# High parts first in every weight unit of a three-pass fp32 trunk: the order of TensorE's matmuls

## The chip, the cores and the metric

One NeuronCore of a Trainium2 chip (trn2) runs the whole kernel. The metric is the device time of one execution in microseconds (us).

## What is computed

A trunk of two layers on 256 tokens of width 1024, in float32:

```
h = x
h = h + recurrent_block(rms_norm(h))   # in projection 1024 -> 2048, conv of 4 taps, RG-LRU gates and scan, out projection
h = h + swiglu(rms_norm(h))            # dense: 1024 -> 2 x 3584 -> 1024
h = h + conformer_conv(rms_norm(h))    # pointwise 1024 -> 2048, GLU, 31 taps, layer norm, silu, pointwise 1024 -> 1024
h = h + moe_swiglu(rms_norm(h))        # 8 experts of the same width as the dense block, 2 per token
out = rms_norm(h)
```

Each weight matrix product is made to nearly full float32 accuracy out of three passes on rounded operands (fp32r). With w = w_hi + w_lo and x = x_hi + x_lo, it is x_hi w_lo + x_lo w_hi + x_hi w_hi.

## The kernel before

**Weight units.** All weights come as 404 units of 1 MB (512 rows by 512 columns, held as 128 partitions by 2048). SyncE loads them in a fixed order into `raw`, 6 slots (`load`, L265; a slot is free when the `w_lo` of the unit six earlier is made, L270). ScalarE rounds a unit to `w_hi` (`split_hi`, L454 to L460; it needs the landing and, of the three slots of `w_hi`, one that TensorE is done with, semaphore `units_used`). VectorE subtracts and gives `w_lo` (`split_lo`, L866 to L871), counted by `lo_ready`; ScalarE's part is counted by `hi_ready`. Units 0 to 13 belong to the recurrent block, 14 to 55 to the dense block, 56 to 67 to the convolution block, 68 to 403 to the experts.

**Activations** are split in the same way: `xt_hi`/`xt_lo` by `norm_hi` (L480, ScalarE) and `norm_lo` (L889, VectorE) from the transposed normed tokens in PSUM, 8 pieces of 128 channels each; `xc_hi`/`xc_lo` and `z_hi`/`z_lo` for the two output projections; `ht_hi`/`ht_lo` for the hidden values before a down projection; `xe_hi`/`xe_lo` for an expert's tokens.

**TensorE** takes the units in order. The three passes stand in one helper and follow one another for each 128 rows k:

```
(sh, sl), (mh, ml) = stat, mov
nc.tensor.matmul(dst, sh, ml, start=start, stop=False, skip_group_check=loose)
nc.tensor.matmul(dst, sl, mh, start=False, stop=False, skip_group_check=loose)
return nc.tensor.matmul(dst, sh, mh, start=False, stop=stop, skip_group_check=loose)
```

(L1468 to L1470). So a unit's first matmul waits for `lo_ready`, and for the remainder of the tokens where these are fresh. Callers: `channel_major` (L1483: weights stationary, 256 tokens moving, 48 matmuls a unit), `token_major` (L1502, L1580 and L1691), `ffn_project` and `ffn_down` (L1594, L1615: two token tiles of 128, 24 matmuls a unit), `last_down` (L1640), and for the experts, which take 128 gathered tokens each, `gate_or_up` and `down` (L1721, L1736: 12 matmuls of 512 columns a unit). `head_gate` (L1550) uses `passes` too.

**An expert step** is one block of 512 hidden channels: gate projection (2 units) into bank 0, transposes of the last step's hidden values (`turn`, L1732), up projection (2 units) into bank 1, down projection of the last step (2 units) into banks 4 and 5. ScalarE makes silu and `ht_hi`, VectorE `hid` (L1254) and `ht_lo` (L1258). In the first two steps VectorE also makes `pick` (L1236) and the row numbers (`find_rows`, L1275), each in its place in VectorE's queue among the splits. The last expert's result is put in place by matmuls (`scatter_last`, L1825), the first two of them between the third and fourth k of the last unit; VectorE adds it (L1338).

**PSUM.** `TURN_BANKS` (L68) says where the normed tokens are transposed. The recurrent output projection leaves its sums in banks 4 to 7, the transposes before the dense block stand in banks 0, 2, 1, 3, and the dense projection writes banks 0 to 3. In the convolution block gates go to banks 0 to 3 and values to 4 to 7; the tap matmuls (L1679) use 0 to 3; mean and variance 4 and 5.

Of the kernel before, what the change touches and what calls it, by code (L numbers as in the profile page):

```python
# [25 lines left out]
ALU = mybir.AluOpType  # L26
# [11 lines left out]
NE = 8  # L38
# [29 lines left out]
TURN_BANKS = ((0, 1, 2, 3), (0, 2, 1, 3), (0, 1, 2, 3))  # L68
# [12 lines left out]
def build(nc, A, out):  # L81
    ctx = ExitStack()
    with ctx:
# [358 lines left out]
        def _(act):  # L442
# [189 lines left out]
            for g in range(2):  # L632

                act.wait_ge(units_used, U_PW1 + 4 * g + 2)
                for i in range(4):
                    if g:
                        act.wait_ge(c_u, i + 1)
                    nc.scalar.activation(sig[:, i, :], ps[:, i, 0:SEQ], ACT.Sigmoid,
                                         bias=colv[:, 4 * g + i, V_PW + 1:V_PW + 2]).then_inc(c_sig, 1)
                for u in range(U_PW1 + 4 + 4 * g, U_PW1 + 8 + 2 * g):  # L640
                    split_hi(u)
# [215 lines left out]
        def _(dve):  # L857
# [231 lines left out]
            def glu(g):  # L1089

                dve.wait_ge(units_used, U_PW1 + 4 * g + 4)
                for i in range(4):
# [3 lines left out]
                        out=upad[:, k, DW_TAPS - 1:], in0=ps[:, 4 + i, 0:SEQ],  # L1096
# [20 lines left out]
            def join_taps(ks):  # L1117
                for k in ks:
                    dve.wait_ge(dve_step, tap_done[k])
                    dve.wait_ge(diag_used, sum(PE_TAPS[n // 4] for n in range(k + 1)))  # L1120
                    nc.vector.tensor_tensor(dw[:, k, :], dw[:, k, :], ps[:, k % 4, 0:SEQ], ALU.add).then_inc(dw_done, 1)
# [342 lines left out]
        def _(pe):  # L1464
# [18 lines left out]
            def channel_major(u0, banks, xt, fresh=None):  # L1483


                for kh in range(2):
                    u = u0 + kh
                    pe.wait_ge(lo_ready, u + 1)
                    q = u % PARTS
                    for nt in range(4):  # L1490
                        for k in range(4):
                            if fresh is not None and nt == 0:
                                pe.wait_ge(xt_lo_ready, fresh + max(4 * kh + k + 1, 2))
                            elif fresh is not None and kh == 0 and k == 0:
                                pe.wait_ge(xt_lo_ready, fresh + 2 * nt + 2)
                            c = slice(k * NC + nt * P, k * NC + nt * P + P)
                            ins = passes(ps[:, banks + nt, 0:SEQ], (w_hi[:, q, c], w_lo[:, q, c]),
                                         (xt[0][:, 4 * kh + k, :], xt[1][:, 4 * kh + k, :]),
                                         start=(kh == 0 and k == 0), stop=(kh == 1 and k == 3))
                    ins.then_inc(units_used, 1)  # L1500

            def token_major(u0, zt, bank, ready, by_tile=False):  # L1502


                for kh in range(2):
                    if not by_tile:
                        pe.wait_ge(ready, kh + 1)
                    for c in range(2):
                        u = u0 + 2 * kh + c
                        pe.wait_ge(lo_ready, u + 1)  # L1510
                        q = u % PARTS
                        for t in range(TT):
                            for k in range(4):
                                if by_tile and c == 0 and t == 0:
                                    pe.wait_ge(ready, 4 * kh + k + 1)
                                s = slice(t * P, (t + 1) * P)
                                ins = passes(ps[:, bank + 2 * t + c, :], (zt[0][:, 4 * kh + k, s], zt[1][:, 4 * kh + k, s]),
                                             (w_hi[:, q, k * NC:(k + 1) * NC], w_lo[:, q, k * NC:(k + 1) * NC]),
                                             start=(kh == 0 and k == 0), stop=(kh == 1 and k == 3))
# [60 lines left out]
            token_major(U_OUT, (xc_hi, xc_lo), 4, z_lo_r, by_tile=True)  # L1580
# [9 lines left out]

            def project(dst, xt_k, q, k, start, stop, loose):
                return passes(dst, xt_k, (w_hi[:, q, k * NC:(k + 1) * NC], w_lo[:, q, k * NC:(k + 1) * NC]), start, stop, loose)

            def ffn_project(side, base, rounds=0, fresh=False):  # L1594

                for kh in range(2):
                    if fresh:
                        pe.wait_ge(xt_lo_ready, KT + 4 * (kh + 1))
                    pe.wait_ge(lo_ready, base + kh + 1 + RAW * rounds)
                    for t in range(TT):  # L1600
                        s = slice(t * P, (t + 1) * P)
                        for k in range(4):
                            kk = 4 * kh + k
                            ins = project(ps[:, 2 * t + side, :], (xt_hi[:, kk, s], xt_lo[:, kk, s]), (base + kh) % PARTS, k,
                                          start=(kk == 0), stop=(kk == KT - 1), loose=False)
# [8 lines left out]

            def ffn_down(j, base, rounds=0, first=False):  # L1615
                for c in range(2):
                    pe.wait_ge(lo_ready, base + c + 1 + RAW * rounds)
                    for t in range(TT):
                        if c == 0:
                            pe.wait_ge(f_htlo, TT * j + t + 1)  # L1620
                        for k in range(4):
                            ins = project(ps[:, 4 + 2 * t + c, :], (ht_hi[:, t, k, :], ht_lo[:, t, k, :]), (base + c) % PARTS, k,
                                          start=(first and k == 0), stop=False, loose=True)
# [16 lines left out]
            def last_down(t, c):  # L1640
                pe.wait_ge(lo_ready, U_PW1 - 1 + c)
                if c == 0:
                    pe.wait_ge(f_htlo, TT * (NB - 1) + t + 1)
                for k in range(4):
                    ins = project(ps[:, 4 + 2 * t + c, :], (ht_hi[:, t, k, :], ht_lo[:, t, k, :]), (U_PW1 - 2 + c) % PARTS, k,
                                  start=False, stop=False, loose=True)
                return ins
# [336 lines left out]
```

## Time and profile before

| | |
|---|---|
| three runs | 1498.22 us median (1495.94 to 1498.63) |
| profiled execution, its own time | 1494.53 us |
| its span in the trace | 1492.6 us |
| mean granted TensorE clock | 0.997 |
| TensorE busy (matmuls) | 1457.5 us, 98% |
| VectorE busy | 1159.7 us, 78% |
| ScalarE busy | 985.0 us, 66% |
| GpSimd busy | 60.1 us, 4% |
| weight units, DMA to landing (median) | expert gate and up 7.5 us, expert down 7.3 us |
| read from HBM | 432.24 MB |

The span goes from the first to the last instruction of the program, the own time adds what lies around it. A matmul's duration in the trace overlaps that of the next one, so the pace is read from start to start. PE is TensorE's matmuls, PEld its weight loads, ACT ScalarE, DVE VectorE, POOL GpSimd. "idle before, released by" tells what ended an engine's idle time. ps is PSUM.

### The profile page before, as it was taken

To read this page: it belongs to the slowest core of one execution; us is meant where nothing else is said; L and a number is where in the kernel's file an instruction comes from. 1 tells how busy PE (TensorE), PEld (TensorE's weight loads), DVE (VectorE), ACT (ScalarE), POOL (GpSimd) and SP (SyncE) were. 2 spreads that over 40 slices of the span, in tenths; PEclk is the share of its full clock that TensorE was granted. 3 is DMA by queue.
4 is the path that set the end of the run, shared out by engine and by line. 5 is a ranking of instruction groups with operands and counts; after the bars stand their busy time and mean duration, and the time that the engine had idled before them with its cause. 6 is when DMAs were issued, how large, how long until landed. Compare 5 with 4: busy or idle time off the path is not lost.

```text
span 1492.6 us, 19381 instructions
## 1 busy us (share of the span) xinstructions
PE 1457.5 (98%) x6921; PEld 1199.7 (80%) x6921; DVE 1159.7 (78%) x928; ACT 985.0 (66%) x858; POOL 60.1 (4%) x75
## 2 busy tenths in 40 slices
PE   7999999999999999999999999999999999999996
PEld 7978888878987778888888888888888888888874
DVE  6784544445895788888888888888888888888896
ACT  6854343434685667777777777777777777777774
POOL 3200000000000100000000000000000000001000
PEclk9999999999999999999999999999999999999998
DMA  9555555554402599999999999999999999999992
GB/s 317 169 187 195 182 188 178 192 173 156 167 14 68 201 330 372 346 386 381 357 374 386 362 357 388 378 340 391 385 350 383 376 355 368 387 373 358 391 386 104
DMA packets 219382, 438.55 MB, mean 294 GB/s; under 512 B 7966, under 2 KB 10014, under 8 KB 219344
## 3 DMA queue, kind: packets, MB, share of 16 engines
q1 hardware_dynamic: 214912, 425.75, 79.5%
q0 software_dynamic: 2896, 10.49, 1.7%
q10 hardware_dynamic: 1536, 1.80, 0.4%
q8 instruction: 24, 0.39, 0.1%
q14 instruction: 14, 0.11, 0.0%
HBM read 432.24 MB, written 5.77 MB: 293 GB/s over the span
## 4 chain that ended last, share of the span: by engine, by line
PE 93%; ACT 3%; DVE 2%; issue 1%; DMA 1%; POOL 0%; DVEq 0%; SPq 0%; ACTq 0%
PE ps L1468 29%; PE ps L1470 29%; PE ps L1469 29%; PE ps L1679 3%; PE ps L1588 2%; ACT w_hi L460 1%; DVE w_lo L870 1%; DMA raw<-in_rec_w_in 1%; PE ps L1772 0%; PE ps L1526 0%; PE ps L1688 0%; PE ps L1752 0%; PE ps L1683 0%; DVE xt_lo L892 0%; ACT rg L556 0%
## 5 line engine op out<-in xcount | busy, mean ns | idle before, releaser
L870 DVE TENSOR_TENSOR w_lo<-raw,w_hi 128x2048 fp32r<-128x2048 f32 x404 | 921.0, 2290 | 248.8 <-ACT w_hi L460 248.6
L460 ACT ACTIVATE w_hi<-raw 128x2048 fp32r<-128x2048 f32 x404 | 773.9, 1919 | 337.2 <-PE ps L1470 333.2
L1468 PE MATMUL ps<-w_lo,xe_hi 128*128 128x512 f32 x896 | 359.9, 402 | 1.5 <-DVE w_lo L870 1.5
L1469 PE MATMUL ps<-w_hi,xe_lo 128*128 128x512 f32 x896 | 353.4, 394 | 0.0
L1470 PE MATMUL ps<-w_hi,xe_hi 128*128 128x512 f32 x896 | 353.4, 394 | 0.0
L1468 PE MATMUL ps<-w_lo,ht_hi 128*128 128x512 f32 x560 | 221.2, 395 | 2.6 <-DVE ht_lo L1258 1.4
L1470 PE MATMUL ps<-w_hi,ht_hi 128*128 128x512 f32 x560 | 221.5, 395 | 0.0
L1469 PE MATMUL ps<-w_hi,ht_lo 128*128 128x512 f32 x560 | 221.1, 395 | 0.0
L1468 PEld LDWEIGHTS ps<-w_lo,xe_hi 128*128 128x128 f32 x896 | 168.9, 189 | 42.1 <-DVE w_lo L870 5.5
L1470 PEld LDWEIGHTS ps<-w_hi,xe_hi 128*128 128x128 f32 x896 | 168.7, 188 | 39.5
L1469 PEld LDWEIGHTS ps<-w_hi,xe_lo 128*128 128x128 f32 x896 | 168.9, 189 | 36.5
L1468 PEld LDWEIGHTS ps<-w_lo,ht_hi 128*128 128x128 f32 x560 | 105.4, 188 | 28.2 <-DVE ht_lo L1258 1.6
L1470 PEld LDWEIGHTS ps<-w_hi,ht_hi 128*128 128x128 f32 x560 | 105.4, 188 | 24.8
L1469 PEld LDWEIGHTS ps<-w_hi,ht_lo 128*128 128x128 f32 x560 | 105.4, 188 | 24.6
L1468 PE MATMUL ps<-w_lo,xt_hi 128*128 128x512 f32 x224 | 89.0, 397 | 0.9 <-DVE xt_lo L892 0.9
L1470 PE MATMUL ps<-w_hi,xt_hi 128*128 128x512 f32 x224 | 88.4, 395 | 0.0
L1469 PE MATMUL ps<-w_hi,xt_lo 128*128 128x512 f32 x224 | 88.4, 394 | 0.0
L1468 PE MATMUL ps<-xt_lo,w_hi 128*128 128x256 f32 x256 | 72.3, 282 | 5.1 <-DVE xt_lo L892 4.0
L1469 PE MATMUL ps<-xt_hi,w_lo 128*128 128x256 f32 x256 | 72.0, 281 | 0.0
L1470 PE MATMUL ps<-xt_hi,w_hi 128*128 128x256 f32 x256 | 72.0, 281 | 0.0
L700 ACT ACTIVATE sil<-ps 128x512 f32<-128x512 f32 x56 | 33.4, 597 | 47.8 <-PE ps L1470 47.8
L1468 PEld LDWEIGHTS ps<-xt_lo,w_hi 128*128 128x128 f32 x256 | 48.2, 188 | 5.7 <-issue 5.7
(235 smaller groups left out, 1178.9 us busy)
## 6 DMA issues: line engine op xcount, KB each, us to landing
raw<-in_moe_w_gate_up SPq DMA_DIRECT2D x224, 1024.0 KB, 7.5
raw<-in_moe_w_down SPq DMA_DIRECT2D x112, 1024.0 KB, 7.3
raw<-in_ffn_w_gate_up SPq DMA_DIRECT2D x28, 1024.0 KB, 5.0
raw<-in_ffn_w_down SPq DMA_DIRECT2D x14, 1024.0 KB, 4.9
raw<-in_cnv_w_pw SPq DMA_DIRECT2D x12, 1024.0 KB, 5.1
raw<-in_rec_w_in SPq DMA_DIRECT2D x8, 1024.0 KB, 11.2
raw<-in_rec_w_out SPq DMA_DIRECT2D x4, 1024.0 KB, 5.0
y_rows<-normed_f POOLq DMA_DIRECT2D x7, 512.0 KB, 7.0
```

Of the source, the lines that this page charges most:

```text
L460: nc.scalar.activation(w_hi[:, part, :], raw[:, slot_n, :], ACT.Copy).then_inc(hi_ready, 1)
L700: nc.scalar.activation(sil[:, 0, :], ps[:, 0, :], ACT.Silu).then_inc(m_sil, 1)
L870: nc.vector.tensor_tensor(w_lo[:, part, :], raw[:, slot_n, :], w_hi[:, part, :].bitcast(F32), ALU.subtract).then_inc(lo_ready, 1)
L1468: nc.tensor.matmul(dst, sh, ml, start=start, stop=False, skip_group_check=loose)
L1469: nc.tensor.matmul(dst, sl, mh, start=False, stop=False, skip_group_check=loose)
L1470: return nc.tensor.matmul(dst, sh, mh, start=False, stop=stop, skip_group_check=loose)
L1588: ins = nc.tensor.transpose(dst[:, q * P:(q + 1) * P], src[:, q * P:(q + 1) * P], ident[:])
L1679: nc.tensor.matmul(ps[:, k % 4, 0:SEQ], diag[:, n % 4, :], upad[:, k, i:i + SEQ], start=(i == 0), stop=(i == PE_TAPS[k // 4] - 1)).then_in ...
```

## The change

In each unit all x_hi w_hi matmuls come first, behind `hi_ready` and the high part of the tokens; then all x_lo w_hi, behind the tokens' remainder; then all x_hi w_lo, behind `lo_ready`. For experts and dense block two helpers do it:

```diff
+            def hi_part(dst, x, q, start=False, loose=True):
+
+                for k in range(4):
+                    nc.tensor.matmul(dst, x[k], w_hi[:, q, k * NC:(k + 1) * NC], start=(start and k == 0), stop=False,
+                                     skip_group_check=loose)
+
+            def lo_part(dst, x, q, stop=False, loose=True):
+
+                for k in range(4):
+                    ins = nc.tensor.matmul(dst, x[k], w_lo[:, q, k * NC:(k + 1) * NC], start=False, stop=(stop and k == 3),
+                                           skip_group_check=loose)
+                return ins
...
                 def gate_or_up(bank, base, rounds=0, tokens=None):
                     for kh in range(2):
+                        q = (base + kh) % PARTS
+                        hi, lo = ([x[:, 4 * kh + k, :] for k in range(4)] for x in (xe_hi, xe_lo))
+                        if tokens is not None:
+                            pe.wait_ge(xe_hi_r, tokens + kh)
+                        pe.wait_ge(hi_ready, base + kh + 1 + RAW * rounds)
+                        hi_part(ps[:, bank, :], hi, q, start=(kh == 0), loose=False)
                         if tokens is not None:
                             pe.wait_ge(xe_lo_r, tokens + kh)
-                        q = weights(base + kh, rounds)
-                        for k in range(4):
-                            kk = 4 * kh + k
-                            ins = project(ps[:, bank, :], (xe_hi[:, kk, :], xe_lo[:, kk, :]), q, k,
-                                          start=(kk == 0), stop=(kk == KT - 1), loose=False)
-                        ins.then_inc(units_used, 1)
+                        hi_part(ps[:, bank, :], lo, q, loose=False)
+                        pe.wait_ge(lo_ready, base + kh + 1 + RAW * rounds)
+                        lo_part(ps[:, bank, :], hi, q, stop=(kh == 1), loose=False).then_inc(units_used, 1)
...
+                def down_half(s, c, base, rounds=0, fresh=False):
+                    q = (base + c) % PARTS
+                    pe.wait_ge(hi_ready, base + c + 1 + RAW * rounds)
+                    if c == 0:
+                        pe.wait_ge(m_hthi, 1 + s)
+                    hi_part(ps[:, 4 + c, :], hidden_tiles(ht_hi, 0), q, start=fresh)
+                    if c == 0:
+                        pe.wait_ge(m_htlo, 1 + s)
+                    hi_part(ps[:, 4 + c, :], hidden_tiles(ht_lo, 0), q)
+                    pe.wait_ge(lo_ready, base + c + 1 + RAW * rounds)
+                    return lo_part(ps[:, 4 + c, :], hidden_tiles(ht_hi, 0), q)
```

`ffn_project`, `ffn_down` and `last_down` are rewritten in the same way, each phase over both token tiles before the next (`last_down`: one tile). `channel_major` goes over its four 128-column blocks and 4 k in each phase. `token_major` goes k by k over both token tiles in the first two phases, so the bank changes at every matmul there:

```diff
+                        pe.wait_ge(hi_ready, u + 1)
+                        for k in range(4):
+                            if c == 0:
+                                pe.wait_ge(ready_hi, 4 * kh + k + 1)
+                            for t in range(TT):
+                                part(0, w_hi, t, k, first=(k == 0))
+                        for k in range(4):
+                            if c == 0:
+                                pe.wait_ge(ready_lo, 4 * kh + k + 1)
+                            for t in range(TT):
+                                part(1, w_hi, t, k)
                         pe.wait_ge(lo_ready, u + 1)
-                        q = u % PARTS
                         for t in range(TT):
                             for k in range(4):
...
+                                ins = part(0, w_lo, t, k, last=(k == 3))
                         ins.then_inc(units_used, 1)
```

The last unit is no longer cut for the placement:

```diff
-                last_down(0, range(4)).then_inc(units_used, 1)
-                last_down(1, range(3))
+                down_half(NE * NB - 1, 0, last).then_inc(units_used, 1)
+                down_half(NE * NB - 1, 1, last).then_inc(units_used, 1)
                 pe.wait_ge(place_r, 1)
                 scatter_last(0)
-                last_down(1, range(3, 4)).then_inc(units_used, 1)
                 scatter_last(1)
```

VectorE makes the first token remainders before the first weight remainder:

```diff
-            split_lo(0)
             dve.wait_ge(colv_ready, 1)
             norm_lo(0, V_MIX)
+            split_lo(0)
             split_lo(1)
```

PSUM sides are swapped, and the mean waits for the tile that is joined out of its bank:

```diff
-TURN_BANKS = ((0, 1, 2, 3), (0, 2, 1, 3), (0, 1, 2, 3))
+TURN_BANKS = ((0, 1, 2, 3), (4, 6, 5, 7), (0, 1, 2, 3))
...
-                channel_major(U_PW1 + 4 * g, 0, xt, fresh=None if g else 2 * KT)
+                channel_major(U_PW1 + 4 * g, 4, xt, fresh=None if g else 2 * KT)
...
-                channel_major(U_PW1 + 4 * g + 2, 4, xt)
+                channel_major(U_PW1 + 4 * g + 2, 0, xt)
...
-                    nc.tensor.matmul(ps[:, k % 4, 0:SEQ], diag[:, n % 4, :], upad[:, k, i:i + SEQ],
+                    nc.tensor.matmul(ps[:, 4 + k % 4, 0:SEQ], diag[:, n % 4, :], upad[:, k, i:i + SEQ],
...
+            pe.wait_ge(dw_done, 5)
             for k in range(KT):
```

with the readers of these banks (L638, L1095, L1121) moved alike. `head_gate` keeps its passes. The number of matmuls, weight loads, splits and DMAs does not change.

## Rows read from the trace of the kernel before

**Rows 1.** Busy time by stretch: us, busy (count) by engine, clock, DMA share, GB/s.

```profile
540.00:1460.00 920.00, 919.98 (x4098) 745.48 (x4098) 798.27 (x460) 673.89 (x447) 27.91 (x17) 1.00 1.02 372
350.00:396.00 46.00, 45.76 (x385) 45.79 (x386) 32.24 (x50) 21.96 (x25) 0.00 (x0) 1.00 0.47 161
```

**Rows 2.** Who TensorE waited for: us, times, longest.

```profile
PE ps L1468 <- DVE w_lo L870: 3.0, 3, 1.5
PE ps L1763 <- DVE pick L1236: 1.9, 1, 1.9
```

**Rows 3.** Groups by line and form: busy, mean ns | idle before, releasers.

```profile
L870 DVE TENSOR_TENSOR w_lo<-raw,w_hi 128x2048 fp32r<-128x2048 f32 x404 | 921.0, 2290 | 248.8 <-ACT w_hi L460 248.6
L460 ACT ACTIVATE w_hi<-raw 128x2048 fp32r<-128x2048 f32 x404 | 773.9, 1919 | 337.2 <-PE ps L1470 333.2 <-DMA raw<-in_rec_w_in 1.8 <-DMA raw<-in_moe_w_gate_up 1.6
```

**Rows 4.** Timeline, TensorE, expert stretch: start us, us, instructions.

```profile
619.66 0.40 PE L1470 MATMUL ps<-w_hi,ht_hi 128*128 128x512 f32 x1
619.99 0.50 PE L1468 MATMUL ps<-w_lo,xe_hi 128*128 128x512 f32 x1
...
637.02 0.40 PE L1470 MATMUL ps<-w_hi,ht_hi 128*128 128x512 f32 x1
637.26 0.40 PE L1468 MATMUL ps<-w_lo,xe_hi 128*128 128x512 f32 x1
637.49 0.39 PE L1469 MATMUL ps<-w_hi,xe_lo 128*128 128x512 f32 x1
```

**Rows 5.** Timeline, the start: ScalarE, VectorE, TensorE.

```profile
12.03 3.03 ACT L485 ACTIVATE xt_hi<-ps,colv 128x256 fp32r<-128x256 f32 x8
...
14.25 3.22 DVE L892 SCALAR_TENSOR_TENSOR xt_lo<-ps,colv,xt_hi 128x256 fp32r<-128x256 f32 x8
...
15.26 0.36 PE L1468 MATMUL ps<-xt_lo,w_hi 128*128 128x256 f32 x1 [2.69 <-DVE xt_lo L892]
```

**Rows 6.** Timeline, entry to the dense block, then its last down projection.

```profile
98.92 3.03 ACT L485 ACTIVATE xt_hi<-ps,colv 128x256 fp32r<-128x256 f32 x8 [4.39 <-PE ps L1479]
...
101.51 0.50 PE L1468 MATMUL ps<-w_lo,xt_hi 128*128 128x512 f32 x1 [0.93 <-DVE xt_lo L892]
...
331.89 1.25 ACT L598 ACTIVATE ht_hi<-ps 128x512 fp32r<-128x512 f32 x2 [5.13 <-PE ps L1588]
...
333.36 0.47 PE L1468 MATMUL ps<-w_lo,ht_hi 128*128 128x512 f32 x1 [0.85 <-DVE ht_lo L1040]
```

**Rows 7.** Timeline, entry to the convolution block.

```profile
348.34 3.03 ACT L485 ACTIVATE xt_hi<-ps,colv 128x256 fp32r<-128x256 f32 x8 [2.11 <-PE ps L1658]
...
350.24 0.36 PE L1468 MATMUL ps<-xt_lo,w_hi 128*128 128x256 f32 x1 [1.34 <-DVE xt_lo L892]
```

**Rows 8.** Timeline, second pointwise projection, fourth tile.

```profile
462.23 0.42 ACT L664 ACTIVATE z_hi<-act_c 128x256 fp32r<-128x256 f32 x1
...
463.16 0.50 PE L1468 MATMUL ps<-w_lo,z_hi 128*128 128x512 f32 x1
```

**Rows 9.** Timeline, third step of the first expert: ScalarE, TensorE.

```profile
525.70 1.92 ACT L460 ACTIVATE w_hi<-raw 128x2048 fp32r<-128x2048 f32 x1 [0.82 <-PE ps L1470]
...
530.85 0.40 PE L1470 MATMUL ps<-w_hi,ht_hi 128*128 128x512 f32 x1
532.76 0.51 PE L1468 MATMUL ps<-w_lo,xe_hi 128*128 128x512 f32 x1 [1.52 <-DVE w_lo L870]
```

**Rows 10.** Timeline, the end: ScalarE, TensorE, VectorE, TensorE.

```profile
1470.98 0.60 ACT L704 ACTIVATE ht_hi<-ps 128x512 fp32r<-128x512 f32 x1 [4.03 <-PE ps L1588]
...
1472.36 0.51 PE L1468 MATMUL ps<-w_lo,ht_hi 128*128 128x512 f32 x1 [1.41 <-DVE ht_lo L1258]
...
1478.69 0.75 DVE L1338 SCALAR_TENSOR_TENSOR res<-ps,gate,res 128x512 f32<-128x512 f32 x1 [1.93 <-PE ps L1829]
1480.41 0.69 DVE L1333 TENSOR_TENSOR ye_lo<-ps,ye_hi 128x512 fp32r<-128x512 f32 x1 [0.97 <-ACT ye_hi L762]
...
1481.16 0.50 PE L1829 MATMUL ps<-ye_hi,place_e 128*128 128x512 f32 x1 [1.41 <-DVE ye_lo L1333]
```

More of the change, by code:

```diff
@@ L1481, in turn_tokens, with channel_major, part @@
                         ins.then_inc(done, 1)
-            def channel_major(u0, banks, xt, fresh=None):
+            def channel_major(u0, banks, xt, fresh=None, apart=True):
                 for kh in range(2):
                     u = u0 + kh
-                    pe.wait_ge(lo_ready, u + 1)
                     q = u % PARTS
+                    def part(weight, token, nt, k, first=False, last=False):
+                        c = slice(k * NC + nt * P, k * NC + nt * P + P)
+                        return nc.tensor.matmul(ps[:, banks + nt, 0:SEQ], weight[:, q, c], xt[token][:, 4 * kh + k, :],
+                                                start=(first and kh == 0), stop=(last and kh == 1))
+                    pe.wait_ge(hi_ready, u + 1)
                     for nt in range(4):
@@ L1492, in channel_major @@
                             if fresh is not None and nt == 0:
[L1493 to L1499, printed above, removed]
+                                pe.wait_ge(xt_hi_ready, fresh + 4 * kh + k + 1)
@@ new lines, in channel_major @@
+                            part(w_hi, 0, nt, k, first=(k == 0))
+                    for nt in range(4):
+                        for k in range(4):
+                            if fresh is not None and nt == 0:
+                                pe.wait_ge(xt_lo_ready, fresh + 4 * kh + k + 1)
+                            part(w_hi, 1, nt, k)
+                    pe.wait_ge(lo_ready, u + 1)
+                    for nt in range(4):
+                        for k in range(4):
+                            ins = part(w_lo, 0, nt, k, last=(k == 3))
@@ L1500, in channel_major, with token_major, part @@
                     ins.then_inc(units_used, 1)
-            def token_major(u0, zt, bank, ready, by_tile=False):
+            def token_major(u0, zt, bank, ready_hi, ready_lo):
                 for kh in range(2):
-                    if not by_tile:
-                        pe.wait_ge(ready, kh + 1)
                     for c in range(2):
                         u = u0 + 2 * kh + c
+                        q = u % PARTS
+                        def part(token, weight, t, k, first=False, last=False):
+                            return nc.tensor.matmul(ps[:, bank + 2 * t + c, :], zt[token][:, 4 * kh + k, t * P:(t + 1) * P],
+                                                    weight[:, q, k * NC:(k + 1) * NC],
+                                                    start=(first and kh == 0), stop=(last and kh == 1))
+                        pe.wait_ge(hi_ready, u + 1)
+                        for k in range(4):
[8 more added lines that the diff above has]
+                                part(1, w_hi, t, k)
@@ L1579, in _ @@
             pe.wait_ge(y_out, 1)
[L1580 removed]
+            token_major(U_OUT, (xc_hi, xc_lo), 4, z_hi_r, z_lo_r)
             pe.wait_ge(y_out, 2)
@@ L1620, in ffn_down @@
                             pe.wait_ge(f_htlo, TT * j + t + 1)
-                        for k in range(4):
-                            ins = project(ps[:, 4 + 2 * t + c, :], (ht_hi[:, t, k, :], ht_lo[:, t, k, :]), (base + c) % PARTS, k,
-                                          start=(first and k == 0), stop=False, loose=True)
+                        hi_part(ps[:, 4 + 2 * t + c, :], hidden_tiles(ht_lo, t), q)
+                    pe.wait_ge(lo_ready, base + c + 1 + RAW * rounds)
+                    for t in range(TT):
+                        ins = lo_part(ps[:, 4 + 2 * t + c, :], hidden_tiles(ht_hi, t), q)
                     ins.then_inc(units_used, 1)
@@ L1815, in wide_pass @@
                 turn(NE * NB - 1)
-                pe.wait_ge(m_htlo, NE * NB)
-                def last_down(c, ks):
-                    q = weights(last + c)
-                    for k in ks:
-                        ins = project(ps[:, 4 + c, :], (ht_hi[:, 0, k, :], ht_lo[:, 0, k, :]), q, k,
-                                      start=False, stop=False, loose=True)
-                    return ins
                 def scatter_last(c):
```

65 lines of the change are left out of this document (35 added, 30 removed).

## The prediction

> **What bounds the kernel now.** I read the busy time by stretches first. From 540 to 1460 us, the expert stretch, TensorE is busy 919.98 of 920.00 us with granted clock 1.00, the higher of its two levels, 2.4 GHz; the convolution projections from 350 to 396 us look alike, 385 matmuls of 256 columns in 46 us, one every 0.12 us [rows 1]. So TensorE sets the pace there, and an order of the same matmuls saves nothing where it never waits. What a reader should look for is the short places where it does wait. The view of who TensorE waited for gives 3.0 us in 3 waits on the remainder of a weight (w_lo) and 1.9 us on pick [rows 2]. The timeline shows the others one by one, each given below: waits on remainders of tokens and of hidden values at the start, the entry and the exit of the dense block, the entry of the convolution block, and at the end. All but the one on pick wait for a remainder that VectorE makes out of a high part that ScalarE has finished earlier. A weight unit needs 1.92 us on ScalarE for the high part, then 2.29 us on VectorE for the remainder [rows 3]. The change lets TensorE start on the high parts.
>
> **The sum, place by place.** Matmuls, weight loads, splits and their durations stay the same in number. The pace of 512 column matmuls is 0.23 us from start to start (637.26 to 637.49) [rows 4].
>
> Start. ScalarE writes 8 token pieces from 12.03 us on, 3.03 us together, (3.03 - 0.5) / 7 = 0.36 apart; VectorE first made w_lo (L909), began xt_lo (L911) at 14.25, and TensorE started at 15.26 [rows 5]. Afterwards TensorE starts at 12.6 with the first piece, takes the fourth at 13.65 and ends its 16 high matmuls at 13.75 + 12 x 0.12 = 15.2, the next 16 (token remainder) at 17.1. VectorE now makes the 8 remainders first, two behind each pair of high pieces: the last pair waits for 15.06 and ends its issue at 16.05, then comes the 2.29 us split, until 18.35. So TensorE idles 17.1 to 18.4 and ends the unit at 20.3, where it ended at 15.26 + 48 x 0.12 = 21.0. Gain 0.7. The swap of the two on VectorE is thus no free gain: the early start of 2.7 us is mostly paid back within the unit. What follows (the four taps, gate sigmoids, scan) hangs on unit ends and moves with it. The first of the three waits on w_lo, in the second half of the input projection, also goes, but the gated values that come next are bound by ScalarE and VectorE, not by those matmuls: worth 0.
>
> Dense block, entry. The fourth high piece is there at 98.92 + 3 x 0.36 + 0.48 = 100.5; TensorE started at 101.51 [rows 6]. Since the transposes now stand in banks 4 to 7, the projection may write banks 0 and 2 while they are still read. Gain 0.95. Exit: the first ht_hi is done at 331.89 + 0.6 = 332.5, the start was 333.36 [rows 6]: 0.8, and ht_lo is there before its four matmuls are due.
>
> Convolution block, entry: xt_hi pieces from 348.34, 0.36 apart; the start was 350.24 [rows 7]. New: fourth piece at 349.9, high phase ends 350.05 + 12 x 0.12 = 351.5, 32 more matmuls end at 355.3; before, 350.3 + 48 x 0.12 = 356.0. Gain 0.7.
>
> Second pointwise projection. Its tiles come from ScalarE one by one, and here the order costs: the fourth z_hi is done at 462.65, behind it stand 18 matmuls (2 + 8 + 8), end 466.9; before, 463.16 + 15 matmuls and a restart, 466.75 [rows 8]. Loss 0.15. The same arithmetic at the recurrent output projection gives +0.1: together nothing.
>
> Expert stretch. One wait on w_lo goes: TensorE's last matmul before it starts at 530.85 and the next at 532.76. ScalarE had begun that unit's high part at 525.70, done at 527.6 [rows 9]. So TensorE goes on at 531.1, and needs w_lo 8 matmuls later, at 532.95, when it is just there (its end is what let the matmul at 532.76 go). Gain 1.7. The wait on pick stays: pick stands behind the splits in VectorE's queue, which start from a unit's end. After 540 us nothing is saved.
>
> End. ht_hi is done at 1471.58; the start was 1472.36 [rows 10]: 0.7. Next, the second half no longer stops for w_lo, and the four placement matmuls that split it go behind it. The first half ends at 1474.4, the second at 1477.2 (ScalarE goes from ht_hi to its high part, 1.92, then comes 2.29 on VectorE: w_lo is made by 1475.8, due 1476.3). Then placement at 1477.2, VectorE's add (0.75) about 1477.95, ye_lo (0.69) from 1478.7, and TensorE's last placement at 1479.4 instead of 1481.16 [rows 10]. Gain 1.75, with the 0.7 in it. VectorE's add is late next.
>
> Bank swaps and the wait for dw_done 5: nothing. The cover is that the mean, which the new wait stands before, needs every tile up to the last anyway, and VectorE joins tile 4 three tiles before that one; without this cover the wait would cost what tile 4 is late. Transfers: loads are released by w_lo of six units before, so they move with the rest; no queue issues more or fewer.
>
> Sum: 0.7 + 0.95 + 0.8 + 0.7 + 1.7 + 1.75 = **6.6 us**.
>
> **An unknown cost: the added waits.** Every changed unit waits twice instead of once, and more for tokens and hidden values; counted through the code 504 waits more. None is unsatisfied in the expert stretch, but does a satisfied one cost? Where a loop turns, with two waits and a branch, the step is 0.24 (637.02 to 637.26) against 0.23 [rows 4]. The lower end is 0, if the register work is done while a matmul runs; a gain is excluded, as a wait does no work. The upper end by this row is 0.01 each, 5.0 us. I take 0: nearest is the plain unit boundary, and most of the 0.01 belongs to the branch. Where the outer loop turns too, 0.33 (619.66 to 619.99) [rows 4].
> The Trainium skill (Advanced Engine Details and Errata, Network/Comms) puts a read of a semaphore's value by a sequencer at 50 to 100 ns; were that paid for each added wait, an estimate from that page is 25 to 50 us more. By that rule, the trace's unit boundaries, which hold such waits already, would stand out by 0.05 us or more, and the 0.24 row shows 0.01; its place among the chances is the third rival's.
>
> **Against the clock of the runs.** The profiled execution took 1494.53 us, the median of the three shown is 1498.22, 3.7 more. I subtract from the median: 1498.22 - 6.6 = **1491.6 us**. If part of these 3.7 us are late landings, the new order bears them better (w_lo is due 8 matmuls later), so up to all of it may go too: 1487.9 as the low side.
>
> **The rivals.**
> Waits at 0.01 us each: gain 6.6 - 5.0 = 1.6, 1496.6 us. For it is the 0.24 row, against it that the branch is in it. Chance 0.07.
> The loads are the hidden bound: then what is won before 540 us is waited off later and only the 1.75 at the end stay, 1496.5 us. Against it: ScalarE waited 333.2 us for TensorE to free a buffer and only 1.6 for an expert gate or up weight to land [rows 3]. Chance 0.05.
> A wait in the middle of a unit breaks TensorE's run of weight loads: a weight load behind a wait can't be fetched ahead, and each of 402 units pays a stop like the outer loop's, 0.10 us: 40 us, less 6.6, 1531.8 us, slower. It decides from 6.6 / 402 = 0.016 us a unit. For it: in the expert stretch no wait stood inside a unit before. Against: waits at the unit boundaries don't show it. Chance 0.05.
> Alternating banks lowers the clock: in the two output projections, 96 matmuls each, the high phases now change bank at every matmul. If the small gaps of that let the clock fall to 1.2 GHz, these 2 x 22 us double: 1498.2 - 6.6 + 44 = 1535.6 us. The windows show 1.00 through the convolution projections, which change banks at every 12th matmul [rows 1]. Chance 0.02.
> The Trainium skill (TensorE: Matmul & The Clock Gate, A second HAM failure mode: psum-queue depth-cycling) tells of a kernel whose cycling through banks made the clock oscillate; no stretch of this trace shows that.
> That the change does not do what it says has no room: TensorE runs its matmuls in the order written.
>
> **How the numbers follow.** The forecast has 0.81, the two rivals near no change 0.12, the two slower ones 0.07. A measurement can tell 0.2%, 3.0 us, from no change; the forecast with half its terms lost still passes that. So faster 0.81, same 0.12, slower 0.07. The range runs from 1487.5 (the low side above and a little scatter) to 1496.8 (the two rivals near no change).
>
> **What would show it.** TensorE's start near 12.6 us with a hole of 1.3 us about 17; no stop at 531; in the expert stretch 0.23 us from start to start, inside units too; the distance from the last hidden transpose to the last placement 1.75 shorter; the waits on w_lo gone from the list except that of the first unit, pick's 1.9 still there. Wrong would be: a step of 0.25 or more at each w_lo wait, a granted clock under 1, or ScalarE waiting tens of us for landings.

## The result and the profile after

The changed kernel took 1487.59 us (median of 5 runs, 1485.6 to 1488.98); beside it the kernel before took 1496.06 (5 runs, 1494.99 to 1498.63). The ratio is 0.9939, 95% interval 0.9924 to 0.9953: faster, by 8.5 us. A second set of runs (experiment 10) gave 0.9940, interval 0.9926 to 0.9953. The forecast was 1491.6 us, from the median of three runs, 1498.22; with 15 to 23 runs on one chip the median of before lies at 1496.1 to 1496.4. The direction is right and the gain is 8.5 us where I had 6.6, taken from a median that was itself 2 us high. The time lies 0.1 us inside the low end of the range, and not for the reason that I gave for that end (late landings): see the part on why the prediction came out as it did.

The profiled execution took 1487.45 us with a span of 1485.4, 7.1 and 7.2 below the profile of before. Busy time of the changed kernel, and its two groups that answer to [rows 3]:

```profile
PE 1457.7 (98%) x6921; PEld 1201.5 (81%) x6921; DVE 1158.8 (78%) x928; ACT 985.2 (66%) x858; POOL 60.8 (4%) x75
...
L870 DVE TENSOR_TENSOR w_lo<-raw,w_hi 128x2048 fp32r<-128x2048 f32 x404 | 920.5, 2290 | 241.9 <-ACT w_hi L460 241.7
L460 ACT ACTIVATE w_hi<-raw 128x2048 fp32r<-128x2048 f32 x404 | 773.9, 1919 | 330.9 <-PE ps L1620 295.6
```

The work is the same; only idle time went. Who TensorE waited for, after (us, times, longest), without the first row, the wait of 5.3 us for the vectors to land, which both kernels have:

```profile
PE ps L1823 <- DVE pick L1236: 1.9, 1, 1.9
PE ps L1521 <- ACT xc_hi L565: 1.4, 1, 1.4
PE ps L1492 <- DVE w_lo L870: 1.1, 1, 1.1
PE ps L1880 <- DVE ye_lo L1333: 1.1, 1, 1.1
PE ps L1521 <- ACT z_hi L664: 1.0, 3, 0.6
PE ps L1608 <- DVE hid L1034: 0.8, 1, 0.8
PE ps L1614 <- ACT ht_hi L704: 0.8, 1, 0.8
```

The three waits on w_lo of [rows 2] are gone; the one on w_lo that stands here is the forecast hole in the first unit. Where TensorE waited for remainders of tokens and hidden values it now waits, for less time, on high parts of ScalarE (xc_hi, z_hi, ht_hi), and pick's 1.9 stands. The entries of the stages, timeline of TensorE after, answering to [rows 6, 7, 9]:

```profile
100.56 1.20 PE L1614 MATMUL ps<-w_hi,xt_hi 128*128 128x512 f32 x4
...
331.72 1.17 PE L1614 MATMUL ps<-w_hi,ht_hi 128*128 128x512 f32 x4
...
347.32 2.81 PE L1492 MATMUL ps<-xt_hi,w_hi 128*128 128x256 f32 x16
...
529.07 1.08 PE L1614 MATMUL ps<-w_hi,xe_hi 128*128 128x512 f32 x4
529.99 1.09 PE L1614 MATMUL ps<-w_hi,xe_lo 128*128 128x512 f32 x4
530.93 1.09 PE L1620 MATMUL ps<-w_lo,xe_hi 128*128 128x512 f32 x4
```

See at 529.07 that the unit which stopped at 532.76 before now passes in three phases, 0.92 and 0.94 us apart, with no idle note at any row. The end, answering to [rows 10]:

```profile
1466.05 1.18 PE L1614 MATMUL ps<-w_hi,ht_hi 128*128 128x512 f32 x4 [0.78 <-ACT ht_hi L704]
...
1468.93 1.08 PE L1614 MATMUL ps<-w_hi,ht_hi 128*128 128x512 f32 x4
...
1471.71 0.39 PE L1880 MATMUL ps<-ye_hi,place_e 128*128 128x512 f32 x1
...
1473.84 0.50 PE L1880 MATMUL ps<-ye_hi,place_e 128*128 128x512 f32 x1 [1.06 <-DVE ye_lo L1333]
```

Setting matmul number n of one trace against number n of the other shows where the profiles part (before minus after, us):

| stretch | forecast | profiles |
|---|---|---|
| start and recurrent block | 0.7 | -0.02 |
| entry of the dense block | 0.95 | 0.97 |
| exit of the dense block | 0.8 | 0.71 |
| entry of the convolution | 0.7 | 0.62 |
| second pointwise projection | -0.15 | -0.23 |
| experts up to 534 us | 1.7 | 1.78 |
| 534 to 1455 us | 0 | 1.87 |
| end | 1.75 | 1.63 |

They make 7.3 at the last placement. Six of the eight terms hold to 0.12 us; the start and the long stretch do not.

### The profile page after: what moved, and what is told of

It reads as the page before. It is cut to its first block, busy times and chain, and to the rows that moved or that the text cites. A ratio compares the mean times of both kernels' runs of the same rounds, so it can differ in the third digit from the quotient of the medians.

```text
span 1485.4 us, 19427 instructions
## 1 busy us (share of the span) xinstructions
PE 1457.7 (98%) x6921; PEld 1201.5 (81%) x6921; DVE 1158.8 (78%) x928; ACT 985.2 (66%) x858; POOL 60.8 (4%) x75
## 4 chain that ended last, share of the span: by engine, by line
PE 94%; ACT 2%; DVE 2%; issue 1%; DMA 0%; POOL 0%; DVEq 0%; ACTq 0%
PE ps L1614 52%; PE ps L1620 26%; PE ps L1492 4%; PE ps L1732 3%; PE ps L1521 3%; PE ps L1608 2%; ACT w_hi L460 1%; DVE w_lo L870 1%; PE ps L1832 0%; PE ps L1546 0%; PE ps L1556 0%; DMA vec_rows<-in_vectors 0%; PE ps L1742 0%; PE ps L1468 0%; PE ps L1812 0%
## 5 line engine op out<-in xcount | busy, mean ns | idle before, releaser
L1614 PE MATMUL ps<-w_hi,xe_hi 128*128 128x512 f32 x896 | 249.8, 400 | 0.0
L1614 PE MATMUL ps<-w_hi,xe_lo 128*128 128x512 f32 x896 | 245.2, 395 | 0.0
L1620 PE MATMUL ps<-w_lo,xe_hi 128*128 128x512 f32 x896 | 244.2, 394 | 0.0
L1614 PE MATMUL ps<-w_hi,ht_hi 128*128 128x512 f32 x560 | 151.2, 395 | 0.9 <-ACT ht_hi L704 0.8
L1620 PE MATMUL ps<-w_lo,ht_hi 128*128 128x512 f32 x560 | 151.4, 396 | 0.0
L1614 PE MATMUL ps<-w_hi,ht_lo 128*128 128x512 f32 x560 | 150.9, 394 | 0.0
L1732 PE MATMUL ps<-upad,diag 128*128 128x256 f32 x232 | 50.5, 379 | 0.6 <-ACT diag L648 0.6
L1614 PEld LDWEIGHTS ps<-w_hi,xt_lo 128*128 128x128 f32 x224 | 42.2, 188 | 9.9
L1620 PEld LDWEIGHTS ps<-w_lo,xt_hi 128*128 128x128 f32 x224 | 42.2, 188 | 10.0
L1732 PEld LDWEIGHTS ps<-upad,diag 128*128 128x128 f32 x232 | 43.7, 189 | 7.2 <-ACT diag L648 1.0
```

Source lines behind the costliest of these rows:

```text
L1614: nc.tensor.matmul(dst, x[k], w_hi[:, q, k * NC:(k + 1) * NC], start=(start and k == 0), stop=False, skip_group_check=loose)
L1620: ins = nc.tensor.matmul(dst, x[k], w_lo[:, q, k * NC:(k + 1) * NC], start=False, stop=(stop and k == 3), skip_group_check=loose)
L1732: nc.tensor.matmul(ps[:, 4 + k % 4, 0:SEQ], diag[:, n % 4, :], upad[:, k, i:i + SEQ], start=(i == 0), stop=(i == PE_TAPS[k // 4] - 1)).the ...
```

## The stretch where nothing was to be saved

The 1.87 us come at ten places, 0.19 to 0.25 each (2.0 together; the matmuls between them give 0.1 back), seven of them where a new expert begins or has just begun (619.99, 741.49, 862.99, 984.49, 1105.99, 1227.49, 1349.08 us) and three in the last steps (1418.22, 1435.65, 1453.08). They are the 0.33 us of [rows 4], which I took for the turn of the outer loop; the interval behind it, 619.99 to 620.32, is 0.33 as well, so each place loses 0.1 us twice. The view of TensorE's waits has no note there. The weight loads have one at nine of the ten. Timeline of the kernel before, weight loads, with VectorE's rows ahead of them:

```profile
616.45 1.28 DVE L1247 TENSOR_TENSOR xe_lo<-ps,xe_hi 128x512 fp32r<-128x512 f32 x2
617.65 4.48 DVE L870 TENSOR_TENSOR w_lo<-raw,w_hi 128x2048 fp32r<-128x2048 f32 x2
...
619.43 0.19 PEld L1470 LDWEIGHTS ps<-w_hi,ht_hi 128*128 128x128 f32 x1
619.99 0.19 PEld L1468 LDWEIGHTS ps<-w_lo,xe_hi 128*128 128x128 f32 x1 [0.37 <-DVE w_lo L870]
620.09 0.19 PEld L1469 LDWEIGHTS ps<-w_hi,xe_lo 128*128 128x128 f32 x1
```

VectorE's first split ends at 617.65 + 2.29 = 619.94, and the load goes at 619.99. In the rows a matmul ends 0.40 us after its start while the next starts after 0.23, so a wait of 0.1 us disappears under the tail of the one before; in the row of the weight load it does not. The list of waits for weight loads, kernel before:

```profile
PEld ps L1468 <- DVE w_lo L870: 6.5, 13, 2.0
```

Thirteen waits on w_lo, not three; nine of the ten places are among them (at 1349.08 the load's 0.43 us are put down to "issue"). VectorE is late at the ten because it first makes the low tokens of the next expert (the row at 616.45; in the last steps it adds up rows instead). Reading every unit of the expert stretch in this way (first matmul minus the end of its w_lo), w_lo was ready a median of 1.14 us ahead, at nine of the ten places 0.05 or 0.06 and at 1349.08 0.15. After, w_lo is wanted at the ninth matmul, some 1.85 us later (8 x 0.23), and all but three units have 1.8 us or more to spare. The same loop turn in the changed kernel, with its last unit before and its first behind:

```profile
616.75 1.10 PE L1614 MATMUL ps<-w_hi,xe_lo 128*128 128x512 f32 x4
617.68 1.10 PE L1620 MATMUL ps<-w_lo,xe_hi 128*128 128x512 f32 x4
618.62 1.10 PE L1614 MATMUL ps<-w_hi,xe_hi 128*128 128x512 f32 x4
```

## The experiments

**1. The order kept, the waits put in front again.** In all changed units the wait for w_lo moves to the head, and VectorE makes the first split ahead of the first token remainders, as in the kernel before:

```diff
-            norm_lo(0, V_MIX)
             split_lo(0)
+            norm_lo(0, V_MIX)
...
                         pe.wait_ge(hi_ready, base + kh + 1 + RAW * rounds)
+                        pe.wait_ge(lo_ready, base + kh + 1 + RAW * rounds)
                         hi_part(ps[:, bank, :], hi, q, start=(kh == 0), loose=False)
...
-                        pe.wait_ge(lo_ready, base + kh + 1 + RAW * rounds)
                         lo_part(ps[:, bank, :], hi, q, stop=(kh == 1), loose=False)
```

> The changed kernel, with its order of matmuls, but every unit waits for w_lo before its first matmul, and split_lo(0) stands ahead of norm_lo(0) again. Theory (the gain in the weight units is waits on w_lo that go, not the order): the 1.94 us where the experts begin and the 0.2 us at each of ten places in the expert stretch come back, and the intervals around 619.99 us read 0.32 to 0.41 us again; the token waits that were split stay gone. 3.5 to 5.5 us above the changed kernel. Rival (the order, one operand kept for four matmuls, is what gains): within 1 us of the changed kernel, and the intervals at those places stay at 0.23.

Measured: 1492.97 us (11 runs), ratio to before 0.9976 (0.9967 to 0.9984), 5.4 above the changed kernel, as expected. The stop where the experts begin is back:

```profile
530.43 0.76 PEld L1614 LDWEIGHTS ps<-w_hi,xe_hi 128*128 128x128 f32 x4 [2.02 <-issue]
...
617.72 0.30 PEld L1614 LDWEIGHTS ps<-w_hi,xe_hi 128*128 128x128 f32 x2 [0.43 <-issue]
```

The second row is the first of the ten places; the interval from matmul to matmul there is 0.41 us. Here two waits stand ahead of the load, and the profile calls the idle time "issue" although VectorE's w_lo is what came last. What is left against the kernel before is what the split waits for tokens and hidden values give: its trace is 2.4 us ahead when the experts begin. From 534 to 1455 us it loses 0.9 us against the kernel before. The order as such gives nothing there.

**2. Before, with the new order in the expert stretch alone.** The function wide_pass is that of the changed kernel.

> The kernel before, with the new order and its waits only in the expert stretch (from 525 us to the end). Theory: of the profile's 7.2 us the 1.94 at the entry, the ten times 0.2 and the 1.6 at the end lie here, so 5.6 us below the kernel before, up to 7.0 if what shows only in the timed runs (some 1.3 us more than in the two profiles) lies in this stretch too. Rival (my prediction, nothing saved between 540 us and the end): 3.5 us below. If the 1.3 us belong to the stages ahead of the experts, 5.6 and no more.

Measured: 1490.67 us (6 runs), ratio 0.9958 (0.9946 to 0.9970), 5.7 below before (the interval allows 4.5 to 8.1). Its trace is 3.50 us ahead at the last placement, and that although it lost 1.52 us between 519 and 523 us that no wait explains (below): 5.0 without it. My 3.5 for these terms is refuted.

**3. A thousand waits more.** The order of before; in each expert unit, ahead of its second, third and fourth triple:

```diff
                         for k in range(4):
+                            if k:
+                                pe.wait_ge(hi_ready, base + kh + 1 + RAW * rounds)
```

> The kernel before, its order unchanged, with three more waits in each weight unit of the expert stretch, ahead of its second, third and fourth triple, all on w_hi of the same unit, which is long there: some 1000 more waits that are always met. Theory (a met wait in the middle of a unit costs nothing): within 1 us of the kernel before. Rivals: 0.01 us each, 10 us slower; the 0.10 us of my rival, 100 us slower.

Measured: 1496.43 us (11 runs), ratio 0.9999 (0.9990 to 1.0008). The interval allows 1.2 us for some 1000 waits, 0.001 us each: a wait that is already met costs nothing that can be seen, in the middle of a unit too. The rival with a stop in the unit (0.10 us each) and the one of 0.01 us are both gone. The Trainium skill (Advanced Engine Details and Errata, Network/Comms) puts the read of a semaphore by a sequencer at 50 to 100 ns; these runs show no such price on TensorE's stream, where by an estimate from that page it would be 50 us or more.

**4. The first split back ahead of the low tokens.** The diff's first hunk of experiment 1 alone, on the changed kernel.

> The changed kernel with split_lo(0) ahead of norm_lo(0) again. Theory: w_lo of the first unit is there some 2 us earlier, the hole of 1.27 us at 17.8 us closes, the low token tiles come late by less than the high-by-high matmuls cover; the first unit ends 0.6 to 1.3 us earlier and the run is as much faster, 0.6 to 1.3 us below the changed kernel. Rival (the low token tiles are then the late ones, behind 2.3 us of split_lo): the hole moves to 16.5 us and is as long; no difference.

Measured: 1486.28 us (5 runs), ratio 0.9933 (0.9920 to 0.9946), 1.3 below the changed kernel. That interval overlaps the changed kernel's, so the size is read from the traces. Its start:

```profile
12.16 2.29 DVE L870 TENSOR_TENSOR w_lo<-raw,w_hi 128x2048 fp32r<-128x2048 f32 x1 [1.77 <-ACT w_hi L460]
...
14.37 3.22 DVE L892 SCALAR_TENSOR_TENSOR xt_lo<-ps,colv,xt_hi 128x256 fp32r<-128x256 f32 x8
...
16.09 2.06 PE L1492 MATMUL ps<-xt_lo,w_hi 128*128 128x256 f32 x16
...
17.99 2.06 PE L1492 MATMUL ps<-xt_hi,w_lo 128*128 128x256 f32 x16
```

against the changed kernel's, where the last phase has the hole:

```profile
13.58 3.23 DVE L892 SCALAR_TENSOR_TENSOR xt_lo<-ps,colv,xt_hi 128x256 fp32r<-128x256 f32 x8 [3.33 <-ACT xt_hi L485]
15.49 3.76 ACT L460 ACTIVATE w_hi<-raw 128x2048 fp32r<-128x2048 f32 x2
15.89 2.06 PE L1492 MATMUL ps<-xt_lo,w_hi 128*128 128x256 f32 x16
...
19.06 2.16 PE L1492 MATMUL ps<-xt_hi,w_lo 128*128 128x256 f32 x16 [1.11 <-DVE w_lo L870]
```

In the changed kernel the first w_hi is done at 11.97 us and VectorE's first token remainder starts at 13.58, so in these 1.6 us the split is done in idle time for the most part; behind the tokens it stands on the path. The last matmul of the first unit starts at 19.77 here and at 20.94 in the changed kernel: that hunk of the change costs 1.2 us.

**5. A filler at the start of the kernel before**, 20 matmuls of ident ahead of the first unit.

> The kernel before, with 20 more 128x128 matmuls of ident (2.1 us at full clock, into a PSUM bank that the first unit then starts anew) in the 2.2 to 3 us in which TensorE waits ahead of its first weight unit. One profiled execution (the one with 1000 added waits) showed the granted clock at 0.51 from 15.7 to 18.7 us behind that wait, which cost it 1.4 us; others kept full clock. Theory (part of what the timed runs show beyond the two profiles is this drop, which the kernel before risks here in some executions and the changed one does not, as it starts 0.1 to 0.3 us behind the last transpose): the median falls 0.5 to 1.0 us below the kernel before, its lowest run is not lower, and its profile shows no drop. Rival (late landings of weights make the rest): no change of the median.

Measured: 1497.83 us (11 runs), ratio 1.0014 (1.0005 to 1.0023): 1.7 slower where 0.5 to 1.0 faster was expected. The trace says why:

```profile
12.25 4.63 PE L1547 MATMUL ps<-ident 128*128 128x128 f32 x40
16.63 0.36 PE L1468 MATMUL ps<-xt_lo,w_hi 128*128 128x256 f32 x1
```

An f32 matmul stands in the trace as two, so the filler ran twice as long as meant and the unit began at 16.63 for 15.26. It shows that 1.4 us at the start go through to the end (1.7 in the medians), and its runs, now without that wait, lie 4.0 us apart, no closer than those of before (3.2). On what the clock costs behind the start's wait it decides nothing.

**6. The matmuls that wait for pick, moved** behind the up-projection of the first expert's second step:

```diff
-                    if fetch is not None:
+                    if fetch is not None and not late:
                         find_source(fetch)
                     gate_or_up(1, first, s)
+                    if late:
+                        find_source(fetch)
```

> The changed kernel with the matmuls that wait for pick in the first expert (1.9 us of idle TensorE at 515.6 us, which neither kernel got rid of) behind that step's up-projection. Theory: the wait goes, and with it the drop of the granted clock that followed it in two of six profiled executions (8 matmuls at 0.43 us in place of 0.23, 1.5 us): 1.9 us below the changed kernel in every run and up to 2.5 in the median, unless the w_hi of a unit just behind comes too late, which would give part of it back. Rival (the ring of the four w_hi or the landings hold the place anyway): the 1.9 us come back as waits on w_hi or w_lo before 535 us, no difference.

Measured: 1484.86 us (5 runs), ratio 0.9925 (0.9911 to 0.9938), 2.7 below the changed kernel, a little more than expected. The rival spoke of four w_hi; there are three. In its timeline the source matmuls stand at 520.75, without a wait, and nothing behind them is late:

```profile
516.72 0.48 DVE L1236 TENSOR_SCALAR pick<-iota,slot 128x128 fp32r<-128x128 f32 x2
...
519.83 1.08 PE L1620 MATMUL ps<-w_lo,xe_hi 128*128 128x512 f32 x4
520.75 0.28 PE L1823 MATMUL ps<-token_ids,pick 128*128 128x2 f32 x2
520.89 1.17 PE L1614 MATMUL ps<-w_hi,ht_hi 128*128 128x512 f32 x4
```

**7. That wait filled** with eight matmuls of no use.

> The changed kernel with eight 128x512 matmuls of no use (1.85 us) in the 1.9 to 2.1 us that TensorE waits for pick at 515.6 us. Nothing is saved by the filling itself. Theory of the clock: no run has the drop behind this wait any more, so its runs lie closer together and the median falls 0.3 to 0.8 us below the changed kernel's 1487.6, the lowest run stays where it is (1485.6). Rival (the drop has nothing to do with the idle time ahead of it): its profile or its runs show it as before, median the same or 0.2 us slower.

Measured: 1487.34 us (5 runs, 1486.15 to 1487.9), ratio 0.9940 (0.9926 to 0.9953). The median is 0.25 below the changed kernel, less than expected and less than five runs can tell: inconclusive on the clock.

**8. Experiments 4 and 6 together.**

> The changed kernel with two edits: split_lo(0) ahead of norm_lo(0) (1.2 us in the profile) and the matmuls that wait for pick behind the up-projection (1.9 us expected). Theory: 3.1 us below the changed kernel and a little more in the median where the clock drop goes too, 1484 us. If the edits do not add up, the end stays at the better one of the two.

Measured: 1484.09 us (5 runs, 1483.64 to 1484.41), ratio 0.9918 (0.9905 to 0.9932): the fastest version here, 3.5 below the changed kernel.

**9 and 10. Both kernels again**, for second profiles.

> The kernel before, unchanged, for a second profile. The 38 timed runs of it so far lie at 1494.6 to 1499.4 us, median about 1496.3; the one profiled, 1494.53, is the lowest of all, with the clock granted at 10.6 us and no drop behind it. Theory (the profile of before was a clean execution, and 0.6 us late grant or 1.5 us drops are what the others have more): the new profile shows the grant at about 12 us, or a drop behind the wait for pick or behind the start's wait, and against the first profile it differs by these stretches alone, to 0.3 us. Rival (late landings stretch waits on w_lo): it differs at the first matmuls of weight units spread over the expert stretch.

> The changed kernel, unchanged, for a second profile and more runs beside the kernel before on one chip. Median 1487.6 again within 0.7, 8.5 to 9 us below the kernel before; the profile at 1486 to 1489, its distance to the first profile made of the grant at the start (0.6) and a drop at 518 us (1.5) alone.

Measured: before 1496.41 (10 runs, ratio to itself 0.9998, 0.9989 to 1.0007), profiled execution 1495.16; changed 1487.54 (5 runs), profiled execution 1485.92. Both expectations on the profiles missed. For the kernel before, the second profile has no drop of the clock either and is 0.28 us off the first at the last placement. The two profiles of the changed kernel agree to 0.1 us at the last placement and differ by 1.5 in the span, all of it behind VectorE's last product and none of it by the clock. The second pair of profiles gives 9.24 us between the kernels where the first gave 7.08; at the last placement it is 7.7 and 7.3.

**11 and 12. VectorE loaded.** One product more ahead of each that makes hid, written to a part that nobody reads, 0.68 us, 56 times, in the kernel before and in the changed one:

```diff
                     dve.wait_ge(units_used, up_done)
+                    nc.vector.tensor_tensor(hid[:, 1, :], sil[:, 0, :], ps[:, 1, :], ALU.mult)
                     nc.vector.tensor_tensor(hid[:, 0, :], sil[:, 0, :], ps[:, 1, :], ALU.mult).then_inc(m_hid, 1)
```

> The kernel before with one more VectorE operation of 0.68 us (sil x PSUM into a part of hid that nobody reads) ahead of each product that makes hid in the experts, 56 times. VectorE is 84% busy there, so it can catch up in each step. Theory (w_lo was ready a median of 1.1 us and at ten places 0.05 us ahead of the first matmul that waits for it, so this order has no reserve): the delay reaches TensorE at the ten places and wherever the reserve is below 0.7 us: 5 to 25 us slower. Rival (the reserve is made good by buffers ahead): within 1 us.

> The changed kernel with the same 56 operations of 0.68 us. Theory (w_lo is first used at the ninth matmul of a unit now, 1.86 us later, and all but a few units have at least 1.8 us of reserve): at most 1.5 us slower, against 5 to 25 us for the kernel before. Rival (the delay reaches TensorE by hid or w_hi, which the order does not help): both lose the same.

Measured: before 1504.01 us (4 runs), ratio 1.0053 (1.0034 to 1.0073), 7.8 above itself unloaded; changed 1488.94 (4 runs), ratio to before 0.9950 (0.9934 to 0.9965), 1.4 above itself unloaded. Waits of weight loads, the loaded kernel before:

```profile
PEld ps L1469 <- DVE w_lo L870: 14.7, 15, 2.6
...
PEld ps L1764 <- DVE pick L1236: 2.7, 1, 2.7
```

and the place of [rows 4] in it:

```profile
621.88 0.19 PEld L1469 LDWEIGHTS ps<-w_lo,xe_hi 128*128 128x128 f32 x1 [0.96 <-DVE w_lo L870]
```

0.37 has become 0.96. In its trace the delay reaches TensorE with 0.45 to 0.60 us at pick, at 532.76, at the ten places and at one more (1400.94), and with 1.24 at a further one, 1395.36 (times of the unloaded kernel before). In the loaded changed kernel it reaches TensorE at pick (0.60) and at 530.93 (0.39, and 0.10 in the interval behind it), and at no unit behind: w_lo is still 1.2 us early at the ten places. The same load costs the old order 7.8 us and the new one 1.4.

## The clock behind a wait

In 4 of the 11 profiles that have the unfilled wait for pick, six to eight matmuls behind it took 0.43 us in place of 0.23. The three profiles in which that wait is filled or gone show none, too few to call the idle time the cause. Busy time by stretch, experiment 2, then the kernel before, at the same place:

```profile
517.42:519.60 2.18, 0.27 (x4) 0.03 (x2) 2.18 (x4) 2.18 (x3) 0.00 (x0) 1.00 1.05 362
519.60:520.10 0.50, 0.50 (x3) 0.50 (x4) 0.50 (x1) 0.50 (x1) 0.00 (x0) 1.00 1.02 389
520.10:523.40 3.30, 3.30 (x9) 2.58 (x8) 2.31 (x2) 0.05 (x1) 0.00 (x0) 0.50 1.05 385
```

```profile
517.47:519.60 2.13, 0.24 (x3) 0.00 (x0) 2.13 (x4) 2.13 (x3) 0.00 (x0) 1.00 1.00 374
...
520.10:523.40 3.30, 3.30 (x15) 2.66 (x15) 2.34 (x2) 0.52 (x2) 0.00 (x0) 1.00 1.05 399
```

The idle time ahead is the same, 1.9 us between matmuls, and the granted clock is 0.50 (1.2 GHz) in one execution and 1.00 (2.4 GHz) in the other: 9 matmuls for 15. It costs 1.5 us (1.2 where six were slow). The kernel of experiment 3 had it once at the start, clock 0.50 from 15.7 to 18.8 us behind 2.2 us without a matmul, 1.4 us lost. And the rise at the very start came at 10.6 us in the first profile of before and at 11.9 in that of the changed kernel, with the same matmuls issued up to there. That is why its start term reads -0.02: its transposes ended 0.6 us later. In experiments 6, 7 and 12, whose start is the changed kernel's and where the clock rose at 10.2, 9.2 and 9.1 us, the last matmul of the first unit starts at 20.28 to 20.35, 0.56 to 0.63 ahead of before. The kernel before does not feel this: in experiment 2, with its start and the rise at 11.5, that matmul starts at 20.91 as in the first profile, since VectorE is at w_lo until 14.3 in any case. So the changed kernel varies from run to run by 0.6, 1.5 and at its end another 1.5 us, about the 3.4 us between the fastest and the slowest of its first five runs.

The projections with alternating banks, kernel after, show no fall:

```profile
74.00:98.00 24.00, 23.18 (x96) 17.61 (x96) 21.48 (x28) 13.24 (x14) 0.00 (x0) 1.00 0.60 195
457.50:482.00 24.50, 23.73 (x101) 18.33 (x102) 15.12 (x18) 13.43 (x22) 0.00 (x0) 1.00 0.28 88
```

The Trainium skill (TensorE: Matmul & The Clock Gate, A second HAM failure mode: psum-queue depth-cycling) describes such a fall in another kernel; with a bank change at every matmul of two phases in three these rows stay at 1.00.

## Why the prediction came out as it did

The mechanism held: TensorE starts on high parts, the remainders are made meanwhile, and each gain is an idle time that goes.

Start, 0.7: this term was too large. The shape was right (a hole of 1.27 us to 19.06), but TensorE began at 13.24 in the profile, not at 12.6. The gain is 0.6 us in executions where the clock rises early and nothing where it rises late, as in the pair of profiles. That the swap on VectorE is no free gain was understated: it loses 1.2 (experiment 4). The wait on w_lo at 63.11 us went too, and its 1.2 us were given back by 98 us: worth 0, as said.

Dense block 0.95 and 0.8, convolution 0.7, pointwise projection -0.15, first expert 1.7, end 1.75: measured 0.97, 0.71, 0.62, -0.23, 1.78, 1.63. At the end VectorE's add and ye_lo are late next, as said.

"After 540 us nothing is saved": this step failed. 1.87 us are saved there, where the sum had 0. The error was in the reading of [rows 4]: 0.33 us was put down to the outer loop and not held against the end of w_lo on VectorE; 0.23 to 0.24 after, at the same loop turn, shows that the loop had no part in it. Experiment 1 brings the waits back, experiment 11 makes them larger by 0.6 us, the amount that VectorE is delayed.

Added waits at 0: right (experiment 3). The rival with a stop in the middle of the unit drew its 0.10 us from the same misread row.

The base: I subtracted from the median of three runs, 2.2 us above that of the set beside the changed kernel. Of the 4.0 us between forecast and time, 2.2 are this. Another 0.7 is what the profiles saved beyond the sum (1.87 more in the long stretch, 0.7 less at the start, 0.4 less in the other terms together). The last 1.2 (with the rounding) are what the runs show beyond the 7.3 of the first pair of profiles. Of these, 0.6 is there in executions where the clock rises early, and the second pair has 0.4 more than the first; the rest is not shown. No row speaks for late landings, on which the low end of the range rested, so that the time is still inside is luck.

Whether the kernel before meets more slow stretches of the clock in its unprofiled runs can be read in part from the mean granted clock of each run. It was 0.996 or less in 41 of 63 runs of the kernel before and in 3 of 10 of the changed one. But at equal clock, 0.997, the means are 1495.3 (19 runs) and 1487.0 (6 runs), still 8.3 apart: the clock makes a few tenths of the difference.

The wait for dw_done 5 cost nothing: the distance between the two traces is 2.25 us at 380 us and still 2.25 at 455, behind it. The swapped banks were not tried by themselves, so how much of the 0.97 at the entry of the dense block needs them stays open.

## What to carry to other kernels

Where one operand is made in two steps, put all work that needs only the first step at the head of each unit and wait for the second inside the unit: a met wait cost nothing here, and the reserve grows by the length of the head phases, here from 0.05 to 1.8 us at the ten places. Look for hidden waits in the rows of the weight loads, and hold each odd interval against the end of what the instruction needs before it is put down to a loop. On the producer's side keep the order by which its idle time is used: the first split belonged ahead of the tokens.

## What was not expected of the hardware

Waits of 0.1 to 0.2 us on TensorE carried no note in its own rows and cost 2 us in sum. The granted clock fell to half behind 1.9 us without a matmul in some executions of one program and not in others. An f32 matmul of ident by ident, 128 columns, stands in the trace as two of 0.11 us; a transpose of the same size stands as one. The time from the start of VectorE's last four products to the end of the span was 7.9 us in one profile of the changed kernel and 6.4 in the other.
